# Turning the residual of the down projection with VectorE and transfers instead of TensorE

**Profile.** The page is one execution under the profiler, slowest core; times in us unless marked ns, Lnnn a source line. Parts: engine busy times, 40 slices in busy tenths (PEclk is TensorE's granted clock), DMA queues, the critical chain, the costliest instruction groups (busy, mean ns, idle before and its releaser), DMA issues.

```text
span 950.1 us, 12131 instructions
## 1 busy us (share of the span) xinstructions
PE 937.5 (99%) x4716; PEld 784.5 (83%) x4716; DVE 616.4 (65%) x736; ACT 416.6 (44%) x472; POOL 100.8 (11%) x116
## 2 busy tenths in 40 slices
PE   8999999999999999999999999999999999999997
PEld 6899889777888788888888887888888888888886
DVE  5877555454678654455545557777777777777776
ACT  6463223332763572233334355434333343455664
POOL 1024232200242000000021003200000000000002
PEclk9999999999999999999999999999999999999999
DMA  7458797122678544233322313343333433255553
GB/s 254 165 155 246 190 249 191 45 78 67 155 194 205 152 116 119 78 91 110 133 89 90 110 45 111 89 133 88 88 88 105 114 90 88 88 192 184 185 189 125
DMA packets 135941, 125.54 MB, mean 132 GB/s; under 512 B 5626, under 2 KB 117598, under 8 KB 135774
## 3 DMA queue, kind: packets, MB, share of 16 engines
q1 hardware_dynamic: 125902, 101.66, 34.5%
q0 software_dynamic: 9856, 23.07, 10.8%
q10 hardware_dynamic: 144, 0.26, 0.1%
HBM read 122.88 MB, written 25.17 MB: 156 GB/s over the span
## 4 chain that ended last, share of the span: by engine, by line
PE 89%; DVE 6%; ACT 3%; issue 1%; DMA 0%; SPq 0%; DVEq 0%; ACTq 0%
PE ps L588 66%; PE ps L1087 6%; PE ps L1099 5%; PE ps L952 5%; DVE wL L1524 1%; PE ps L632 1%; PE ps L732 1%; PE ps L723 1%; PE ps L716 1%; ACT wH L1147 1%; PE ps L966 1%; PE ps L982 1%; ACT L1147 1%; PE ps L738 1%; DVE hgF L1524 0%
## 5 line engine op out<-in xcount | busy, mean ns | idle before, releaser
L588 PE MATMUL ps<-hH,wH 128*128 128x512 f32 x784 | 308.5, 394 | 4.1 <-DVE wL L1524 3.8
L588 PE MATMUL ps<-hH,wL 128*128 128x512 f32 x784 | 305.3, 389 | 0.0
L588 PE MATMUL ps<-hL,wH 128*128 128x512 f32 x784 | 305.1, 389 | 0.0
L1524 DVE TENSOR_TENSOR wL<-raw,wH 128x2048 fp32r<-128x2048 f32 (+3 forms) x119 | 209.5, 1768 | 54.0 <-ACT wH L1147 53.8
L1147 ACT ACTIVATE wH<-raw 128x2048 fp32r<-128x2048 f32 (+3 forms) x119 | 176.0, 1488 | 146.9 <-PE ps L588 146.3
L588 PEld LDWEIGHTS ps<-hH,wH 128*128 128x128 f32 x784 | 147.2, 188 | 37.9 <-DVE wL L1524 5.5
L588 PEld LDWEIGHTS ps<-hH,wL 128*128 128x128 f32 x784 | 147.1, 188 | 30.8
L588 PEld LDWEIGHTS ps<-hL,wH 128*128 128x128 f32 x784 | 147.2, 188 | 30.2 <-issue 0.2
L1147 ACT ACTIVATE ca<-za,par 128x512 f32<-128x512 f32 x22 | 18.0, 816 | 97.5 <-DVE za L1524 97.5
L1531 DVE SCALAR_TENSOR_TENSOR ca<-za,par,ca 128x512 f32<-128x512 f32 x44 | 33.1, 752 | 26.9 <-ACT ca L1147 24.1
L1531 DVE SCALAR_TENSOR_TENSOR cu<-zu,par,cu 128x512 f32<-128x512 f32 x44 | 33.1, 752 | 26.8 <-ACT cu L1147 24.0
(11 more groups left out here) (301 smaller groups left out, 1469.8 us busy)
## 6 DMA issues: line engine op xcount, KB each, us to landing
raw<-in_w_in SPq DMA_DIRECT2D x57, 512.0 KB, 4.7
raw<-in_w_up SPq DMA_DIRECT2D x44, 512.0 KB, 4.4
t<-in_w_down POOLq DMA_DIRECT2D x66, 256.0 KB, 5.1
raw<-t SPq DMA_DIRECT2D x11, 768.0 KB, 4.6
raw<-in_w_branch SPq DMA_DIRECT2D x24, 256.0 KB, 4.2
t<-t POOLq DMA_DIRECT2D x22, 256.0 KB, 9.1
raw<-in_w_down SPq DMA_DIRECT2D x10, 512.0 KB, 3.5
raw<-in_w_out SPq DMA_DIRECT2D x8, 512.0 KB, 4.0
```

The lines of the kernel that those rows point to most:

```text
L588: last = pe.matmul(out_ap, a, b, start=start and k + m == 0, stop=stop and m == 2 and k == len(terms) - 1)
L1524: q.sig(dve.tensor_tensor(out_ap, a, b, op), sem)
```

**Timings so far.**

| | us |
|---|---|
| median of 3 runs | 951.78 (951.52 to 952.91) |
| profiled execution, its own time | 951.89 |
| its span, first to last instruction | 950.1 |
| PE busy | 937.5 (99%) |
| DVE busy | 616.4 (65%) |
| ACT busy | 416.6 (44%) |
| POOL busy | 100.8 (11%) |

**Task.**

```python
h = rms_norm(x, norm_ffn_g)
z = h @ w_up                                   # 512 x 1024 @ 1024 x 5632
zc = conv_b + sum(shift(z, j) * conv_w[j])     # causal, 3 taps, per column
a, u = jnp.split(zc, 2, axis=-1)
x = x + (silu(a) * u) @ w_down                 # 512 x 2816 @ 2816 x 1024
return rms_norm(x, final_norm_g)
```

**Modification.** The transposes of `residual` go. Instead, during the up stage, DVE turns `xT` in blocks of 32x32 (`turned(k)`, one instruction for each of the eight feature tiles) into `tblk`, which lies where the parts `sH`, `sL` of the down stage come later. A turn within blocks of 32 leaves the blocks in the wrong quarter of the partitions; sixteen transfers, each from one quarter of 32 partitions to another (128 KB, 2 MB in all), put them in place, into `res`, which lies where `xT` was. DVE does two turns after each odd slot from 1 to 7, for which slots 0 to 7 are now written out and the loop has six turns. SP issues the loads of slots 0 to 9, then waits for all eight turns, issues the sixteen transfers, and goes on with slot 10.

In the down stage ACT copies `res` into the banks (`seeds`: two copies of 128x512 each after m = 0, m = 3 and m = 5), PE waits for them (`d_seed`) before m = 0, 6 and 12, and for the fourth quarter DVE reads `res` itself at m = 7, in two instructions in place of one. ACT waits for the transfers before its first write over `tblk` (the first `sH`).

Beside that four semaphores of the start are put together into two, which changes their counts and not the order, and the counts of `d_sum` after the removed transposes fall by one. The diff, without these:

```diff
+        tblk = at("tblk", S_AT[0], [P, 4, NT, KD, 32])
+        res = at("res", U0, [P, NT, 4, KD, 32])
...
+        TURN = KD // 2
...
+        def res_half(t, half):
+            return res[:, t, :, 4 * half:4 * half + 4, :].rearrange("p c k j -> p k c j")
+
+        def as_res(row):
+            return row.rearrange("p (k c j) -> p k c j", c=4, j=32)
...
-            with sp.Fori(0, NP) as i:
+            with sp.Fori(0, TURN + 1) as i:
                 for k in range(2):
                     load_up(Slot(N_UP + k, i, 2), i + NP * k)
+            sp.wait_ge(t_turn, KD)
+            for a in range(4):
+                for c in range(4):
+                    sp.dma_start(res[32 * a:32 * a + 32, :, c, :, :].rearrange("p t k j -> p t (k j)"),
+                                 tblk[32 * c:32 * c + 32, a, :, :, :].rearrange("p t k j -> p t (k j)")
+                                 ).then_inc(x2_in, 16)
+            with sp.Fori(0, NP - TURN - 1) as i:
+                for k in range(2):
+                    load_up(Slot(N_UP + 2 * TURN + 2 + k, i, 2), i + (TURN + 1 + NP * k))
...
-            pe.wait_ge(d_m1, 1)
-            residual((2, 3), range(4), 4)
             for m in range(STEPS - 3):
+                if m % NG == 0:
+                    pe.wait_ge(d_seed, 2 * (m // NG) + 2)
                 pe.wait_ge(d_lo, lows(m))
...
-                if m == 2:
-                    pe.wait_ge(d_out, 1)
-                    residual((0, 1), range(4), 6)
-                elif m == 3:
-                    pe.wait_ge(d_out, 4)
-                    residual((2, 3), range(4, 8), 2).then_inc(d_sum, 1)
-                elif m == 8:
-                    residual((0, 1), range(4, 8), 0)
...
+                if i == 0:
+                    act.wait_ge(x2_in, 272)
...
+            def seeds(tiles, half, b):
+                for t in tiles:
+                    do(as_res(ps[:, b + t % 2, :]), res_half(t, half), ACT.Copy, d_seed)
...
                     do(m1[:, :, :], ps[:, 4:6, :], ACT.Copy, d_m1)
+                    act.wait_ge(d_m1, 1)
+                    seeds((2, 3), 0, 4)
+                elif m == 3:
+                    act.wait_ge(d_out, 1)
+                    seeds((0, 1), 0, 6)
+                elif m == 5:
+                    act.wait_ge(d_out, 3)
+                    seeds((0, 1), 1, 0)
...
-            for k in range(2):
-                n = Slot(N_UP + k)
-                ffn(n, 0, k, lambda: lo(n + 2))
-            turns = NP - 2
+            def turned(k):
+                q.sig(dve.transpose(tblk[:, :, :, k, :].rearrange("p a t j -> p t a j"),
+                                    xT[:, k, :].rearrange("p (t a i) -> p t a i", a=4, i=32)), t_turn)
+
+            for i in range(TURN):
+                for k in range(2):
+                    n = Slot(N_UP + 2 * i + k)
+                    ffn(n, i, k, lambda: lo(n + 2))
+                    if k == 1:
+                        for e in range(2):
+                            turned(2 * i + e)
+                    elif i:
+                        act_sums(i - 1)
+            turns = NP - 1 - TURN
             with dve.Fori(0, turns) as i:
...
                 elif m == 7:
-                    dve.wait_ge(d_sum, 5)
-                    tt(over(2, 1), ps[:, 2:4, :], over(2, 1), ALU.subtract, d_out)
+                    dve.wait_ge(d_out, 4)
+                    dve.wait_ge(x2_in, 272)
+                    for t in (2, 3):
+                        y = as_res(otok[:, t, S:D])
+                        tt(y, res_half(t, 1), y, ALU.subtract, d_out if t == 3 else None)
```

More of the change, by code:

```diff
@@ L339, in hybrid_layer @@
         dve_step, act_step = sems("dve_step act_step")
[L340 to L343, removed]
+        (set_up, att_zero, par_T, par_ready, std_ready, rstd_ready, xT_out, h_hi, h_ready, row_out, fn_arg,
+         fn_out, wide_ready, tab_out, tab_ready) = sems(
+             "set_up att_zero par_T par_ready std_ready rstd_ready xT_out h_hi h_ready row_out fn_arg "
+             "fn_out wide_ready tab_out tab_ready")
         (hg_sig, hg_arg, hg_ln, hg_G, hg_eG, hg_e16, hg_qs, hg_qin, hg_enG, hg_diff, hg_ed, hg_kq, hg_og,
@@ L362, in hybrid_layer @@
         t_sum = sems("t_sum")[0]
+        t_turn, d_seed = sems("t_turn d_seed")
         d_hi, d_lo, d_done = sems("d_hi d_lo d_done")
@@ L1069, in _ @@
                     up(Slot(N_UP + 2 + k, i, 2))
[L1072 to L1079, removed]
             def half_product(i, q, b):
@@ L1189, in _ @@
             do(rstd[:, NT:2 * NT], ssq[:, 0:NT], ACT.Sqrt, std_ready, scale=1.0 / D, bias=eps[:, 0:1])
[L1190 to L1194, removed]
+            act.wait_ge(fn_arg, 1)
+            do(lbt[:, 1, :], lbt[:, 0, :], ACT.Exp, fn_out)
+            act.wait_ge(fn_arg, 2)
+            do(trig[:, 0], ang[:, :, :], ACT.Sin, fn_out, scale=0.5)
+            do(trig[:, 1], ang[:, :, :], ACT.Sin, fn_out)
             def swaps(dst, src, done):
@@ L1446, in late_upper @@
                 elif (m - 4) % NG == NG - 1:
-                    act.wait_ge(d_sum, 7 + 2 * ((m - 4) // NG))
+                    act.wait_ge(d_sum, 6 + 2 * ((m - 4) // NG))
                 else:
@@ L1613, in _ @@
             logits = par[:, R_HG + H:R_HG + 2 * H]
-            tt(lbt[:, 0, :], logits, logits, ALU.subtract, lb_arg)
+            tt(lbt[:, 0, :], logits, logits, ALU.subtract, fn_arg)
             for dst, f in steps:
@@ L1620, in _ @@
             ts(ang[:, :, :], ang[:, :, :], float(np.float32(3.1415925)), -float(np.float32(3.1415925)), ALU.min,
-               ALU.max, ang_ready)
+               ALU.max, fn_arg)
             dve.wait_ge(const_in, 6 * 16)
-            dve.wait_ge(lb_exp, 1)
+            dve.wait_ge(fn_out, 1)
             q.sig(dve.reciprocal(lbt[:, 0, :], lbt[:, 1, :]))
@@ L1690, in job @@
                 elif n == 1:
-                    dve.wait_ge(sin_ready, 2)
+                    dve.wait_ge(fn_out, 3)
                     tt(whole[0][:, :, :], trig[:, 0], trig[:, 0], ALU.mult)
@@ L2129, in _ @@
                 for k in range(2):
-                    n = Slot(N_UP + 2 + k, i, 2)
-                    ffn(n, i + 1, k, lambda: lo(n + 2))
+                    n = Slot(N_UP + 2 * TURN + k, i, 2)
+                    ffn(n, i + TURN, k, lambda: lo(n + 2))
                     if k == 0:
-                        act_sums(i)
+                        act_sums(i + (TURN - 1))
                 q.leave(turns)
@@ L2180, in _ @@
                 elif m == 7:
-                    dve.wait_ge(d_sum, 5)
-                    tt(over(2, 1), ps[:, 2:4, :], over(2, 1), ALU.subtract, d_out)
+                    dve.wait_ge(d_out, 4)
[3 more added lines that the diff above has]
+                        tt(y, res_half(t, 1), y, ALU.subtract, d_out if t == 3 else None)
                 elif m == 9:
                     for t in (2, 3):
-                        dve.wait_ge(d_sum, 4 + t)
+                        dve.wait_ge(d_sum, 3 + t)
                         added(t, 4, uu, 0, ALU.add, d_out)
@@ L2198, in _ @@
                     for t in range(2):
-                        dve.wait_ge(d_sum, 8 + t)
+                        dve.wait_ge(d_sum, 7 + t)
                         added(t, 6, m1, 0, ALU.add, d_out)
@@ L2204, in _ @@
             for t in range(2):
-                dve.wait_ge(d_sum, 10 + t)
+                dve.wait_ge(d_sum, 9 + t)
                 added(t, 0, uv, 1, ALU.subtract, d_out)
```

**Estimate beforehand.** PE, busy 99% of the span, was taken to bound the kernel. Terms -3.5 + 5.75 + 0.1 = +2.3 us on the profiled execution's 951.89 gave 954.1 us against 951.78, range 949.5 to 960.

**Outcome.** The edit cost 0.75% of the run time.

The changed kernel takes 959.66 us (median of 6 runs, 958.38 to 960.28) against 952.60 of the kernel before in the same comparison (951.52 to 953.02): a ratio of 1.0075, 95% interval 1.0065 to 1.0086. It is slower by 7.1 us, where 954.1 was forecast and 949.5 to 960 given. The profiled execution, the fastest of the six, took 958.38 with a span of 956.6, 6.5 us more than before by either number; what the other five add is in no trace.

What follows compares the result with a forecast made beforehand.

Steps and rivals of the forecast that it cites:

- The forecast's own band: Whole run: load late, PE waits 3.6 to 7.2 us in all, time 952.0 to 955.6 us; chance 0.45.
- the price of turns of 1.2 us: Rival, DVE in the up stage: turns take 1.2 us instead of 0.65, everything 4.4 later, 958.5 us; chance 0.10.
- The transposes: PE, down stage: removing 32 transposes, four blocks of 0.88 us each, saves 3.5 us.
- DVE's turns: DVE, up stage: eight turns of 0.65 us, the last ending at 692.0 (bounds 689.9 and 699.6), by itself delaying nothing.
- SP's issues: SP before the load of slot 10: sixteen issues of 0.45 us take 7.2 us, bounds 5.3 and 7.6.
- What is queued of the 2 MB: Load of slot 10: transfers still queued ahead add 1.0 us to its landing; bounds nothing and 6.9.
- the third rival: Up stage: transfers touching a quarter of the partitions run at half a load's rate, 961.0 us; chance 0.10.
- PE's wait: PE at slot 10, up stage: wL done at 709.8 where 704.6 was wanted, 5.2 us of idle PE.
- Slot 11: Up stage: DVE needs 11.43 us from wL of slot 10 to the next, PE only 10.88, losing 0.55.
- the fourth rival: PE: the 5.2 us wait lets the clock fall, 1 to 2 us more, about 956; chance 0.08.
- The down stage: PE: waiting for ACT's copies and later wL of m = 2 costs 0.1 us, bounds 0 and 0.5.
- My rule: Up stage, slot 10: wL is done 4.2 us before PE needs it; a later load uses this slack, then PE waits.

Runs made afterwards that it cites:

- version with the batch behind the loads: Changed kernel with SP issuing the loads of slots 10 and 11 before the wait for turns and the sixteen transfers: 948.44 us, ratio 0.9962 to the kernel before.
- 28 transposes alone: Kernel before with one transpose instead of eight in each of four calls, 28 of 32 blocks missing from the output: 949.22 us, ratio 0.9965.
- GpSimd's queue: Changed kernel with the wait for the turns and the sixteen issues moved from SP to GpSimd: 948.80 us, ratio 0.9966 to the kernel before.
- four ahead: Changed kernel with four of the sixteen transfers before the loads of slots 10 and 11, twelve behind: 949.66 us, ratio 0.9977 to the kernel before.
- PE kept busy: Changed kernel with 30 extra unused matmuls of 128x512 on PE between slots 9 and 10: 957.15 us, ratio 1.0058 to the kernel before.
- eight ahead: Changed kernel with eight of the sixteen transfers before the loads of slots 10 and 11, eight behind: 952.57 us, ratio 1.0004 to the kernel before.

**Why the prediction came out as it did.**

Right in direction and mechanism, too small in size: +2.3 us were forecast on the profiled execution and +6.5 came. The forecast's own band, 952.0 to 955.6, was missed. That 959.66 still lies under the 960 of the range is luck, by 0.3 us: the top was set for the price of turns of 1.2 us, and they take 0.61. Term by term:

- **The transposes**, -3.5: held. The version with the batch behind the loads gains 3.4 with everything else in place, and 28 transposes alone 2.7. From its first matmul to its last the down stage takes 105.24 us instead of 108.69, 3.45 less.
- **DVE's turns**, last one at 692.0: 691.0. Half of that is that the stage began 0.48 earlier in this execution; a turn takes 0.61 instead of 0.65, and slots 2 to 7 take 9.3 where I took 9.35.
- **SP's issues, the step that failed.** I took 0.45 us an issue, from a run of loads from HBM, with bounds up to 0.47. It was 0.65 with the gap, because both ends lie in SBUF, a kind that no row of before showed. 16 x 0.2 = 3.2 us. The bounds should have been open upward for an operation that the trace does not have, as they were for the turns.
- **What is queued of the 2 MB**, 1.0: nothing to speak of. From 698 to 700 the transfers move 199 GB/s at a DMA share of 0.88: SP sets the pace, 128 KB every 0.65 us, and each lands 2.4 us after its issue. Divided by the share, an estimate, they could move 226 GB/s on this queue, against 290 for a load. On GpSimd's queue, which issues one every 0.55 us (238 GB/s), they moved 201 to 203 GB/s from 697 to 701, with nothing beside them and at a DMA share of 1.02 to 1.05: there the transfers and not the issues set the pace. So the third rival, half the rate of a load, was too dark, and on SP's queue what there is of it hides behind SP. The Trainium skill (SBUF — State Buffer, on the DMA port swizzle) gives 32 partitions 8 of 16 ports, half of 435 GB/s; the 201 to 203 on GpSimd's queue are close under that, and on SP's queue no run let the transfers go faster than SP issues them.
- **PE's wait**, 5.2: 7.67. The turns and the missing queue took off 2.1; the sixteen issues, 10.44 instead of 7.2, put on 3.2, the way into the next loop of loads 0.35, a landing of 5.1 instead of 4.5 another 0.6; and PE was there 0.4 earlier, at 704.2, which lengthens the wait and not the run. From when the next matmul was due, 704.05, it is 7.8.
- **Slot 11**, 0.55: nothing, since slot 10 ran at the lower clock and DVE had time. With four ahead, where the clock stayed, 0.28 is listed, and with PE kept busy 0.26; by the distances of the matmuls it is 0.54 in both, so the term was right for a clock that stays.
- **The clock**, the fourth rival, had 0.08 and came, on top of the forecast: 2.4 us, within the 1 to 2 I gave but for 0.4. I had made it depend on a wait of nearly 5 us; the run with eight ahead shows it at 2.3.
- **The down stage**, 0.1: nothing. The copies end at 903.8 and PE comes at 905.4, where a cover of 1.2 was foreseen.

Together, on the profiled execution: 7.8 of wait and 2.6 in slot 10 are the 10.4 of the up stage; with -3.45 in the down stage and the 0.48 that this execution began earlier, 10.42 - 3.45 - 0.48 = 6.5. My rule that each microsecond of SP's delay becomes PE's after about 4 us of slack was right; the longer wait, which is for the most part the price of an issue, and slot 10 at the lower clock are the difference, 2.6 each, less the 0.55 and 0.1 that did not come and the 0.48 of the earlier start.

**What to carry to other kernels.**

Here a transfer cost the issuing queue its time, 0.65 us, before it cost anybody bytes: count the issues that a batch puts ahead of the next load, at the price of their own kind, and compare with the load's slack. Put a batch that nobody needs soon behind the loads that are due, or on a queue without any. Where a wait of PE is long enough for its clock to fall, it costs more than its length.

**What was not expected.**

An issue between two SBUF tiles takes SP 0.60 us, whether over 32 or 128 partitions and whether in one run or four; one from HBM beside it takes 0.42, over 32 or 128.

PE's clock can fall after a wait of little over 2 us, and needn't. At the start of the ten profiled executions PE waits 1.6 to 2.5 us for the first weights. In three of them the clock falls, after 2.12, 2.35 and 2.46 us; in seven it stays up, after 1.64 to 2.13. In the profiled execution of the kernel before the clock stays up (windows as above):

```profile
12.00:14.00 2.00, 1.67 (x8) 1.07 (x7) 1.93 (x5) 1.77 (x5) 0.00 (x0) 1.00 1.11 320
14.00:16.00 2.00, 2.00 (x10) 1.56 (x10) 1.70 (x7) 1.98 (x3) 0.00 (x0) 1.00 1.08 327
```

In that of the version with the batch behind the loads, after an equal wait of 2.12 us, it falls:

```profile
12.00:14.00 2.00, 1.80 (x5) 1.06 (x4) 1.90 (x5) 1.77 (x5) 0.00 (x0) 0.53 1.10 307
14.00:16.00 2.00, 2.00 (x7) 1.54 (x7) 1.48 (x6) 1.68 (x3) 0.00 (x0) 0.62 1.06 333
```

Six matmuls behind it that take 2.7 us instead of 1.4 make some 1.3 us of difference. The 30 runs of the kernel before beside the experiments fall in two groups: 21 from 951.4 to 952.0 at a mean clock of 0.998 to 1.000, and 9 from 952.5 to 953.3 at 0.996 to 0.998. That the start is what makes the two groups was not tested. The Trainium skill (TensorE: Matmul & The Clock Gate, Part 1) says that the gate watches activity in windows that run on without regard to the kernel, so where an idle stretch falls in them would count; these two starts agree with it, and nothing here shows the windows themselves.
